# A hybrid RG-LRU and attention layer: where a modulation chunk stands in a step's DMA queue

## The chip, the cores and the metric

The kernel runs on the 8 cores of one Trainium2 chip. Each core owns 256 of the 2048 latent tokens and runs the same program on its own inputs, with no exchange between cores. The metric is the device time in microseconds of the slowest core.

## The reference, cut to what matters

One layer over 2048 latent tokens of width 1024 with 256 context tokens ahead of them. The parts that matter here:

```python
sh1, sc1, g1, sh2, sc2, g2 = split(silu(c) @ w_mod + b_mod, 6)   # w_mod: 1024 x 6144
h = rms_norm(x) * (1 + sc1) + sh1
xr, xg, q, k, v = split(h @ w_in)
xr = dwconv(xr)                                   # 4 taps
r, i = sigmoid(xr @ w_a + b_a), sigmoid(xr @ w_i + b_i)
a = exp(-8 * r * softplus(-lam)); u = sqrt(1 - a * a) * (i * xr)
y = scan(a, u, forward) + scan(a, u, backward)    # starts from the context's state
out = concat(norm(gelu(xg) * y), norm(attention(q, k, v))) @ w_out
x = x + g1 * out
x = x + g2 * conv_ffn(rms_norm(x) * (1 + sc2) + sh2)
return rms_norm(x)
```

The first two of the six vectors (shift and scale ahead of the first norm) are needed at the start. The other four (g1, sh2, sc2, g2), 4096 columns of `w_mod`, are needed only where the output projection is added to the residual.

## The kernel before, in words

Everything is f32; large products are split into three passes (hi by hi, hi by lo, lo by hi). A core's program has these stages: the first modulation chunks and the norm, the input projection of its own window, the windowed attention (to about 205 us in the profile), the recurrence (to about 437 us), the output projection, and the FFN (from about 477 us) with streamed weights.

The recurrence needs a state that comes through all blocks of the sequence, so a core also computes, for the seven blocks of 256 tokens that are not its own, a reduced chain: project, convolve, gate, scan. These are the seven steps j = 0 to 6 of the recurrence (`UNITS` = 7). Passes 0 and 1 are the context's, 2 and 3 (both in step 0) the core's own tokens in either direction, pass 4 + j the block j; `STEP_PASSES` says that step j runs the gates of pass j + 3, so of the block that the step ahead projected.

What the engines do in step j, each in program order, tied together by semaphores alone:

- TensorE (lines 1045 to 1067): `project_unit(j)` (96 matmuls, line 1004), which waits for the block's lo part, for the row of token norms and for the PSUM bank; `gate_products` of the step's pass (8 products, line 1035), which wait for the convolved block; `unit_row(j + 1)` (line 1720); and `modulate(j + 1)` (line 1015), the product of silu(c) with a chunk of 512 columns of `w_mod`. `modulate(0)` stands in step 0 ahead of that step's gates. Chunk n is read by `modulate(n)`, eight in all.
- ScalarE (lines 767 to 787): `cut_unit(j + 1)` (line 656, the block's hi part), the eight sigmoids (line 706), the norm row (line 663), then tanh, exp and square root with their table loads.
- VectorE (lines 1547 to 1573): `unit_lo(j + 1)` (line 1291), `take_unit(j)` (lines 1403 to 1406, waits for `project_unit(j)`), `gate_input` (line 1423, waits for the sigmoids), in steps 1 to 5 some work for the core's own tokens, `convolve(2 + j)` (lines 1325 to 1329), `input_scale`, `scan_input` and the scan (line 1451).
- SyncE (lines 470 to 486) issues the loads of the step, and waits at each for its buffer to be free. The chunk has one buffer of 2 MB, `wmod_rest`: chunk n + 1 may be loaded when `modulate(n)` has run. The blocks (1 MB) have two buffers; block j + 2 waits for `unit_lo(j)`. The gate weights (0.5 MB a pass) have three; pass p + 3 waits for the products of pass p. Waits and issues are done strictly in order, so a wait also holds back whatever stands behind it.

After step 6 SyncE waits for the last projection and issues the output weights and the FFN's stream.

Of the kernel before, what the change touches and what calls it, by code (L numbers as in the profile page):

```python
# [184 lines left out]
def build(nc, a, out):  # L185
    ctx = ExitStack()
    with ctx:
# [211 lines left out]
        with nc.Block() as block:  # L399
# [3 lines left out]
            def _(sp_q):  # L403
# [47 lines left out]
                def load_unit(j):  # L451

                    if j >= 2:
                        sp_q.wait_ge(s_ulo, CUT_PARTS + j - 2)
                    sp_q.dma_start(x_unit[j % 2][:], a["x_units"][j]).then_inc(s_x[j % 2], 16)

                def load_gates(p):

                    if p >= GATE_RING:
                        sp_q.wait_ge(s_g, 8 * (p - GATE_RING + 1))  # L460
                    sp_q.dma_start(gate_w[p % GATE_RING][:], a["gates"][PASSES[p][1]]).then_inc(s_gw[p % GATE_RING], 16)

                def load_mod2(i):

                    if i >= 1:
                        sp_q.wait_ge(s_mod2, i)
                    sp_q.dma_start(w_mod2[:], a["w_mod"][MOD1_CHUNKS + i]).then_inc(s_wm2, 16)
# [10 lines left out]
                for p in FIRST_PASSES:  # L478
                    load_gates(p + GATE_RING)
                for j in range(UNITS):  # L480
                    if j + 2 < UNITS:
                        load_unit(j + 2)
                    for p in STEP_PASSES[j]:
                        if p + GATE_RING < N_PASS:
                            load_gates(p + GATE_RING)
                    load_mod2(j + 1)


                sp_q.wait_ge(s_xr, UNITS)
# [64 lines left out]
            def _(act):  # L554
# [154 lines left out]
                def rate_tanh(p):  # L709

                    _, slot, n = PASSES[p]
                    r, _, t = buffers(p)
                    if p in SCALED:
                        act.wait_ge(s_rate, 1)
                        act.wait_ge(s_sig, 8 * p + RT)
                        for k in range(RT):
                            th = act.activation(t[:, k, 0:n], r[:, k, 0:n], ACT.Tanh, scale=rate_tanh_col[:, slot * RT + k:slot * RT + k + 1])
                        th.then_inc(s_tanh, 1)
                        return
                    act.wait_ge(s_s, RT * RATED[p])  # L720
                    act.activation(t[:, :, 0:n], r[:, :, 0:n], ACT.Tanh, scale=LRU_C / 2).then_inc(s_tanh, 1)

                def decays(passes):
                    for p in passes:
                        _, slot, n = PASSES[p]
                        r = buffers(p)[0]
                        act.wait_ge(s_tanh, p + 1)
                        if p in SCALED:
                            for k in range(RT):
                                e = act.activation(r[:, k, 0:n], r[:, k, 0:n], ACT.Exp, scale=rate_exp_col[:, slot * RT + k:slot * RT + k + 1])  # L730
                            e.then_inc(s_dec, 1)
                            continue
                        act.activation(r[:, :, 0:n], r[:, :, 0:n], ACT.Exp, scale=-LRU_C).then_inc(s_dec, 1)
                    for p in passes:
                        n = PASSES[p][2]
                        t = buffers(p)[2]
                        act.activation(t[:, :, 0:n], t[:, :, 0:n], ACT.Sqrt).then_inc(s_root, 1)
# [1117 lines left out]
```

## Time and profile before

| | us |
|---|---|
| median of 3 runs (lowest, highest) | 693.86 (688.43, 697.42) |
| the profiled execution's own time | 688.55 |
| its span, core 0, the slowest | 686.7 |
| spans of cores 1 to 7 | 672.7, 681.7, 680.4, 682.0, 673.7, 675.7, 685.5 |
| busy on core 0: TensorE, VectorE, ScalarE, GpSimd | 547.0, 475.4, 355.4, 156.9 |
| TensorE's mean granted clock, core 0 | 0.903 |

Spans run from a core's first to its last instruction; the execution's time is 1.85 us longer than the longest span. The profile shows core 0 unless another core is named. Its chain of work that ended last is followed back from the last instruction to what released each step; a transfer in that chain is time in which nothing but this transfer was waited for. "Granted clock" is the share of TensorE's full speed, 2.4 GHz, so 0.50 is 1.2 GHz. Starts of matmuls that follow each other tell their pace; a single one's duration also holds the time in the pipeline.

### The profile page before, as it was taken

How to read it: one execution, taken by the hardware profiler on the slowest of the kernel's cores; microseconds unless marked ns; L12 is line 12 of the kernel's file. 1: busy time of each engine (PE TensorE's matmuls, PEld its weight loads, DVE VectorE, ACT ScalarE, POOL GpSimd, SP SyncE). 2: the span in 40 equal slices, each digit the busy share in tenths (PEclk: the TensorE clock that was granted, in tenths of full speed). 3: DMA queues.
4: the chain of work that ended last, by engine and by line, in shares of the span. 5: the costliest groups of instructions: out<-in, count | busy, mean ns of one | idle time of the engine just before them, and what ended most of it. 6: DMA issues, size and time to landing. Idle time of an engine off the chain costs nothing.

```text
span 686.7 us, 9812 instructions; the slowest of 8 cores (672.7 to 686.7 us)
## 1 busy us (share of the span) xinstructions
PE 547.0 (80%) x3810; PEld 483.8 (70%) x3810; DVE 475.4 (69%) x863; ACT 355.4 (52%) x564; POOL 156.9 (23%) x73
## 2 busy tenths in 40 slices
PE   2667999759899639485595998744899999999993
PEld 1217999747788428284573886633899999999992
DVE  2499299486747972949678598797456666666664
ACT  3526663644559481835628368344555555555533
POOL 0060361530001000000000000050645555555510
PEclk9966999979999958897887999985899999999998
DMA  8997585860007151505314359030456655655501
GB/s 254 343 331 245 173 208 150 196 214 1 1 1 246 31 172 43 214 5 210 153 63 165 118 190 352 4 123 1 130 178 185 184 184 183 185 185 185 184 1 61
DMA packets 24974, 103.93 MB, mean 151 GB/s; under 512 B 2528, under 2 KB 6624, under 8 KB 21856
## 3 DMA queue, kind: packets, MB, share of 16 engines
q1 hardware_dynamic: 22912, 95.97, 42.8%
q10 hardware_dynamic: 2016, 7.34, 3.9%
q8 instruction: 30, 0.49, 0.3%
q14 instruction: 16, 0.13, 0.1%
HBM read 99.09 MB, written 1.05 MB: 146 GB/s over the span
## 4 chain that ended last, share of the span: by engine, by line
PE 55%; DVE 24%; DMA 10%; ACT 8%; issue 2%; SPq 0%; POOL 0%; DVEq 0%; ACTq 0%
PE psum L1126 18%; PE psum L1139 9%; PE psum L1004 9%; DMA wmod_rest<-in_w_mod 7%; PE psum L896 4%; PE psum L1035 3%; PE psum L1015 3%; DMA x_own<-in_x_own 3%; PE psum L982 2%; PE psum L961 2%; DVE x_own L1190 2%; DVE gated_input L1451 1%; DVE xc L1327 1%; PE psum L924 1%; DVE x L1639 1%
## 5 line engine op out<-in xcount | busy, mean ns | idle before, releaser
L546 POOL TENSOR_TENSOR stream_lo<-stream_raw,stream_hi 128x1024 fp32r<-128x1024 f32 x44 | 106.3, 2439 | 335.6 <-ACT stream_hi L795 335.6
L1126 PE MATMUL psum<-h_hi,stream_hi 128*128 128x258 f32 x352 | 101.8, 289 | 8.0 <-DVE h_lo L1678 7.9
L1126 PE MATMUL psum<-h_lo,stream_hi 128*128 128x258 f32 x352 | 100.8, 286 | 0.0
L1126 PE MATMUL psum<-h_hi,stream_lo 128*128 128x258 f32 x352 | 100.7, 286 | 0.0
L1695 DVE TENSOR_TENSOR act<-silu_gate,conv_val 128x256 f32<-128x256 f32 x22 | 43.5, 1975 | 53.9 <-ACT silu_gate L838 53.8
L1126 PEld LDWEIGHTS psum<-h_hi,stream_hi 128*128 128x128 f32 x352 | 67.8, 193 | 9.6 <-issue 8.6
L795 ACT ACTIVATE stream_hi<-stream_raw 128x1024 fp32r<-128x1024 f32 x66 | 67.1, 1051 | 11.8 <-PE psum L1139 11.3
L1126 PEld LDWEIGHTS psum<-h_lo,stream_hi 128*128 128x128 f32 x352 | 68.3, 194 | 0.0
L1126 PEld LDWEIGHTS psum<-h_hi,stream_lo 128*128 128x128 f32 x352 | 67.8, 193 | 0.0
L1004 PE MATMUL psum<-x_unit_hi,wxr_hi 128*128 128x256 f32 x224 | 65.8, 294 | 0.0
L1004 PE MATMUL psum<-x_unit_lo,wxr_hi 128*128 128x256 f32 x224 | 64.5, 288 | 0.0
L1004 PE MATMUL psum<-x_unit_hi,wxr_lo 128*128 128x256 f32 x224 | 64.3, 287 | 0.0
L1015 PE MATMUL psum<-wmod_rest,silu_c_for_rest 128*32 128x512 f32 x128 | 23.8, 882 | 45.1 <-DMA wmod_rest<-in_w_mod 45.1
L706 ACT ACTIVATE decay<-psum,par 128x256 f32<-128x256 f32 x36 | 15.5, 474 | 79.5 <-PE psum L1035 79.3
L1035 PE MATMUL psum<-xc,gate_w 128*128 128x256 f32 (+1 forms) x176 | 43.7, 400 | 12.3 <-ACT decay_own L706 5.3
L1139 PE MATMUL psum<-act_hi,stream_hi 128*128 128x256 f32 x176 | 50.3, 286 | 2.0 <-DVE act_lo L1702 2.0
L1004 PEld LDWEIGHTS psum<-x_unit_hi,wxr_hi 128*128 128x128 f32 x224 | 44.2, 197 | 9.0 <-issue 9.0
L1139 PE MATMUL psum<-act_lo,stream_hi 128*128 128x256 f32 x176 | 50.3, 286 | 0.0
L1139 PE MATMUL psum<-act_hi,stream_lo 128*128 128x256 f32 x176 | 50.1, 285 | 0.0
L518 POOL TENSOR_TENSOR win_lo<-win_raw,win_hi 128x1024 fp32r<-128x1024 f32 x14 | 34.3, 2457 | 59.2 <-ACT win_hi L580 59.2
L1035 PEld LDWEIGHTS psum<-xc,gate_w 128*128 128x128 f32 x176 | 31.3, 196 | 22.5 <-ACT decay_own L706 5.7
L1004 PEld LDWEIGHTS psum<-x_unit_lo,wxr_hi 128*128 128x128 f32 x224 | 44.3, 198 | 0.0
(297 smaller groups left out, 1429.1 us busy)
## 6 DMA issues: line engine op xcount, KB each, us to landing
stream_raw<-in_stream SPq DMA_DIRECT2D x66, 512.0 KB, 4.2
wmod_rest<-in_w_mod SPq DMA_DIRECT2D x8, 2048.0 KB, 8.9
win_raw<-in_w_in SPq DMA_DIRECT2D x14, 512.0 KB, 6.9
x_tokens<-in_x_tokens ACTq DMA_DIRECT2D x14, 512.0 KB, 6.2
x_unit<-in_x_units SPq DMA_DIRECT2D x7, 1024.0 KB, 10.6
wmod<-in_w_mod SPq DMA_DIRECT2D x3, 2048.0 KB, 28.1
gate_w<-in_gates SPq DMA_DIRECT2D x11, 512.0 KB, 4.9
x_own<-in_x_own SPq DMA_DIRECT2D x4, 1046.0 KB, 12.7
```

The source lines that it names most:

```text
L518: nc.gpsimd.tensor_tensor(win_lo[IN_SLOT[n]][:], win_raw[n % IN_RING][:], win_hi[IN_SLOT[n]][:].bitcast(F32), ALU.subtract).then_inc(s_win ...
L546: nc.gpsimd.tensor_tensor(s_lo[c][:], s_raw[raw_at(n)][:], s_hi[c][:].bitcast(F32), ALU.subtract).then_inc(s_slo["pool"], 1)
L706: act.activation((r, i)[gate][:, t, 0:n], psum[:, 4 + (8 * p + gt) % GATE_BANKS, 0:n], ACT.Sigmoid, bias=col("gate_b", slot * 2 * RT + gt) ...
L795: act.activation(s_hi[cut_at(n)][:], s_raw[raw_at(n)][:], ACT.Copy).then_inc(s_shi, 1)
L896: mm = pe.matmul(bank[:, 0:w.stop - w.start], w_part[n][:, kt, :], x_part[:, kt, w], start=(kt == 0 and w_part is win_hi and x_part is xw_ ...
L961: tp = pe.transpose(dst, prob[c % 2][:, b * P:(b + 1) * P], ident[:])
L1004: mm = pe.matmul(bank, w_part[:, t, kt, :], x_part[j % 2][:, kt, :], start=(kt == 0 and w_part is wxr_hi and x_part is x_hi), stop=(kt == ...
L1015: mm = pe.matmul(psum[at:at + STRIP, 7, :], silu_rest[:, first:first + STRIP], w_mod2[:, kt, :], start=(j == 0 and kt < STRIPS), stop=(j = ...
L1035: pe.matmul(psum[:, 4 + (8 * p + gt) % GATE_BANKS, 0:n], gate_w[p % GATE_RING][:, gt, :], xc[q % 2][:, t, 0:n], start=True, stop=True).the ...
L1126: mm = pe.matmul(psum[:, bank, 0:EXT], w_part[c][:, kt, :], x_part[:, kt, :], start=(kt == 0 and w_part is s_hi and x_part is h2_hi), stop ...
L1139: mm = pe.matmul(dst, w_part[c][:, m, :], x_part[j % 2][:], start=(j == 0 and i == 0 and m % 2 == 0), stop=(j == FT - 1 and i == 2 and m % ...
L1695: v.did(dve.tensor_tensor(act32[j % 2][:], silu_g[j % 2][:], acc_v[j % 2][:], ALU.mult))
```

## The change

In each step the issue of the next modulation chunk moves from the end of SyncE's list to its head, ahead of the block's load and the gate weights' loads. Its own wait (for `modulate(j)`) goes with it. No instruction is added or taken away on any engine, and no buffer changes.

```diff
                 for j in range(UNITS):
+                    load_mod2(j + 1)
                     if j + 2 < UNITS:
                         load_unit(j + 2)
                     for p in STEP_PASSES[j]:
                         if p + GATE_RING < N_PASS:
                             load_gates(p + GATE_RING)
-                    load_mod2(j + 1)
```

`load_mod2(i)`, `load_unit(j)` and `load_gates(p)` are the three helpers above it:

```python
def load_unit(j):
    if j >= 2:
        sp_q.wait_ge(s_ulo, CUT_PARTS + j - 2)
    sp_q.dma_start(x_unit[j % 2][:], a["x_units"][j]).then_inc(s_x[j % 2], 16)
def load_gates(p):
    if p >= GATE_RING:
        sp_q.wait_ge(s_g, 8 * (p - GATE_RING + 1))
    sp_q.dma_start(gate_w[p % GATE_RING][:], a["gates"][PASSES[p][1]]).then_inc(s_gw[p % GATE_RING], 16)
def load_mod2(i):
    if i >= 1:
        sp_q.wait_ge(s_mod2, i)
    sp_q.dma_start(w_mod2[:], a["w_mod"][MOD1_CHUNKS + i]).then_inc(s_wm2, 16)
```

## Rows read from the trace of the kernel before

**Rows 1.** The page, chain that ended last: share of the span by engine, line or transfer.

```profile
PE psum L1126 18%; PE psum L1139 9%; PE psum L1004 9%; DMA wmod_rest<-in_w_mod 7%; PE psum L896 4%; PE psum L1035 3%; PE psum L1015 3%; DMA x_own<-in_x_own 3%; PE psum L982 2%; PE psum L961 2%; DVE x_own L1190 2%; DVE gated_input L1451 1%; DVE xc L1327 1%; PE psum L924 1%; DVE x L1639 1%
```

**Rows 2.** The chain in order of time (start us, us, what), recurrence steps, core 0.

```profile
246.70 11.17 DMA wmod_rest<-in_w_mod
257.92 3.64 PE psum L1015 x16
261.56 12.73 PE psum L1004 x96
```

**Rows 3.** Timeline of SyncE's DMA issues, 185 to 440 us (merged issues: first start, stretch).

```profile
235.03 11.62 SPq L461 DMA_DIRECT2D gate_w<-in_gates  x2
...
247.18 0.43 SPq L455 DMA_DIRECT2D x_unit<-in_x_units  x1
...
364.20 29.96 SPq L467 DMA_DIRECT2D wmod_rest<-in_w_mod  x3
```

**Rows 4.** DMA issue to landing: later chunks, recurrence blocks, then the page's first chunks.

```profile
DMA to landing us min/median/max: 8.0/8.9/11.2
...
DMA to landing us min/median/max: 7.0/11.0/13.1
...
wmod<-in_w_mod SPq DMA_DIRECT2D x3, 2048.0 KB, 28.1
```

**Rows 5.** Waits of VectorE, 261.66 to 406.5 us, core 0 (total us, times, longest).

```profile
DVE xr_unit L1403 <- PE psum L1004: 31.4, 5, 12.7
DVE gated_input L1423 <- ACT gated_input L706: 8.8, 4, 2.7
```

**Rows 6.** Timeline of VectorE, recurrence steps, core 0 (idle before and releaser in brackets).

```profile
259.37 2.29 DVE L1291 TENSOR_TENSOR x_unit_lo<-x_unit,x_unit_hi 128x2048 fp32r<-128x2048 f32 x1 [0.30 <-ACT x_unit_hi L656]
274.33 0.17 DVE L1403 COPY xr_unit<-xr_halo 128x8 f32<-128x8 f32 x1 [12.67 <-PE psum L1004]
...
278.63 1.23 DVE L1423 TENSOR_TENSOR gated_input<-gated_input,xc 128x1024 f32<-128x1024 f32 x1 [0.84 <-ACT gated_input L706]
...
303.20 0.17 DVE L1403 COPY xr_unit<-xr_halo 128x8 f32<-128x8 f32 x1 [8.68 <-PE psum L1004]
...
388.00 0.17 DVE L1403 COPY xr_unit<-xr_halo 128x8 f32<-128x8 f32 x1 [4.28 <-PE psum L1004]
...
406.49 0.17 DVE L1403 COPY xr_unit<-xr_halo 128x8 f32<-128x8 f32 x1
```

**Rows 7.** Timeline of TensorE: later chunks, gates, row, and two matmuls after a wait.

```profile
226.71 1.92 PE L1015 MATMUL psum<-wmod_rest,silu_c_for_rest 128*32 128x512 f32 x16
...
241.63 4.67 PE L1035 MATMUL psum<-xc,gate_w 128*128 128x258 f32 x10 [5.32 <-ACT decay_own L706]
...
320.49 0.41 PE L1004 MATMUL psum<-x_unit_hi,wxr_hi 128*128 128x256 f32 x1
...
320.92 0.41 PE L1004 MATMUL psum<-x_unit_hi,wxr_lo 128*128 128x256 f32 x1
...
391.31 0.60 PE L1720 MATMUL psum<-ident,unit_token_rstd 128*128 128x128 f32 x4
391.84 1.92 PE L1015 MATMUL psum<-wmod_rest,silu_c_for_rest 128*32 128x512 f32 x16
...
405.32 3.67 PE L1035 MATMUL psum<-xc,gate_w 128*128 128x256 f32 x16
```

**Rows 8.** Windows: busy us (count) of PE, PEld, DVE, ACT, POOL; granted clock; DMA share; GB/s.

```profile
234.30:236.30 2.00, 2.00 (x8) 1.32 (x8) 1.97 (x5) 1.16 (x3) 0.00 (x0) 1.00 0.23 33
...
241.60:246.10 4.50, 4.47 (x11) 3.55 (x12) 1.43 (x4) 2.62 (x6) 0.00 (x0) 0.50 0.00 0
...
393.80:405.50 11.70, 11.70 (x97) 11.70 (x98) 11.49 (x23) 6.96 (x10) 0.00 (x0) 1.00 0.49 181
```

**Rows 9.** Timeline of ScalarE, 258 to 408 us, core 0: the cut of block 3.

```profile
287.65 1.90 ACT L656 ACTIVATE x_unit_hi<-x_unit 128x2048 fp32r<-128x2048 f32 x1
```

**Rows 10.** Waits of VectorE, 240 to 412 us, core 7.

```profile
DVE xr_unit L1403 <- PE psum L1004: 29.0, 5, 11.0
```

## The prediction

> **What bounds the kernel now.** I read the chain of waits by share first: two thirds of the span are TensorE lines of the FFN and the projections, which the change doesn't touch, and one transfer holds 7%, the chunk `wmod_rest` [rows 1]; 7% of 686.7 us is some 48 us. The chain in order of time says where: in the recurrence the path runs chunk (11.17 us), `modulate` (3.64), `project_unit` (12.73) [rows 2], and round again; the pattern stands there five times, the last with the chunk issued at 364.20 us [rows 3]. SyncE's issues say why [rows 3]: the gate weights stand ahead of the chunk, and their merged row (235.03, lasting 11.62) ends at 246.65, when step 0's last products are done. The chunk goes out then, and `modulate` is the next thing TensorE wants. So the whole way to landing, 8.0 to 11.2 us [rows 4], is open. The block goes out right behind the chunk (247.18) [rows 3], so it never made the chunk late.
>
> The next bound is read from VectorE. Between 261.66 us, where it has cut block 2 (259.37 + 2.29), and 406.49, where it takes block 6 [rows 6], it idles 31.4 us for `project_unit` and 8.8 for the sigmoids behind it [rows 5]: 40.2 of 144.8 us. Its own work ends the gain where TensorE's waits would allow more.
>
> **The change, part by part.** Eight loads of the chunk are issued. The first stands ahead of the loop. Those of steps 5 and 6 have nothing left ahead of them (block 7 and passes 11 and 12 don't exist) and aren't moved in effect; they show what the change does to the rest. Their row merges three issues from 364.20 [rows 3], and no chunk wait stands ahead of `modulate(6)`: it follows the norm row (391.31 + 0.60) at 391.84 and takes 1.92 us [rows 7]. So five loads move, each past one block (1 MB) and one gate load (0.5 MB; in step 0 two).
>
> *The chunk.* Chunk 1 can go out when `modulate(0)` ends, 226.71 + 1.92 = 228.6 us [rows 7], and with the longest landing seen, 11.2 [rows 4], is there at 239.8, ahead of the row that ends step 0 at about 247.0. In the later steps project, gates and row lie between one `modulate` and the next: 11.7 [rows 8] + 3.67 + 0.60 [rows 7] = 16.0 us, against 8.0 to 11.2. All five waits go.
>
> *What takes over, step 1.* TensorE leaves step 0's gates at 1.2 GHz (granted clock 0.50 [rows 8], after a wait of 5.32 us [rows 7]). `modulate(1)` then costs between 1.92 [rows 7] and 3.64 [rows 2], the projection between 11.7 [rows 8] and 12.73 [rows 2]; the low clock makes me take the dear ends: 247.0 + 3.64 + 12.73 = 263.4 us. VectorE is ready at 261.66, bound by ScalarE and itself, so it waits 1.7 us in place of 12.67, and behind that 0.84 as now [rows 6]. With the cheap ends it waits nothing.
>
> *Steps 2 to 6.* TensorE needs 16.0 + 1.92 = 17.9 us a step. VectorE from 303.20 to 406.49 [rows 6] has 103.3 us less the waits left, 40.2 − 12.67 − 0.84 − 8.68 = 18.0: 85.3 us in four steps, 21.3 each. So VectorE becomes the bound and its waits there vanish. Only step 5 is shorter, 406.49 − 388.00 [rows 6] less about 2.65 (the largest sigmoid wait [rows 5]), 15.8 us; block 6's projection starts as it begins and needs 11.7. VectorE keeps 1.7 + 0.84, so the gain on core 0 is 40.2 − 2.5 = 37.7 us.
>
> *The moved-past loads.* Block 3 was issued at 247.18 [rows 3]; now it waits for `modulate(1)`, so goes at about 250.7, lands 7.0 to 13.1 us later [rows 4], so by 263.8, and is wanted by `cut_unit(3)`, which stands at 287.65 [rows 9] and comes forward with step 1 by 274.33 − 263.4 = 10.9 us [rows 6], to 276.7. Cost nothing: the cover is step 1's work on ScalarE; without it, whatever a landing exceeds 26 us (276.7 − 250.7) by would delay ScalarE's and VectorE's chain. Block 2 now waits until 228.6 and is wanted before VectorE's cut at 259.37 [rows 6]. Gate weights wait for the same products as before, and are wanted three passes later: nothing. In step 0 SyncE now stands at `modulate(0)` with block 2 and two gate loads behind it; that wait ends at 228.6, ahead of the first products. GpSimd and ScalarE's queue pass nothing.
>
> *Transfers beside compute.* Chunks now land during projections. In 393.80 to 405.50 one does, DMA share 0.49, and the projection still takes 11.7 us at granted clock 1.00 [rows 8]: nothing.
>
> *The tail.* From 406.49 VectorE's chain runs as before. SyncE's wait for the last projection ends some 4 us ahead of VectorE (15.8 − 11.7), so the output weights are no later. Neither gain nor loss.
>
> **Sum.** Core 0: 686.7 − 37.7 = 649.0. Core 7 had 685.5, but waited only 29.0 us for projections [rows 10]; with the same 8.8 and 2.5 left it gains 35.3 and ends at 650.2, now the slowest. With the 1.85 us between span and time: 652.1, a gain of 36.4 on the execution's own 688.55. That execution lies 5.3 under the median of the runs (693.86) and at their lowest; by the median it would be 657.4. I take 654.
>
> **Rivals.**
>
> *The clock stays low; slower than before.* With VectorE the slower, TensorE waits for it in every step, 21.3 − 17.9 = 3.4 us in all, in two or three pieces. After 5.32 us of waiting the clock was 0.50 [rows 7, 8]. At 1.2 GHz matmuls start 0.215 us apart ((320.92 − 320.49) / 2 [rows 7]), so the projection is 96 × 0.215 = 20.6 us, sixteen gate matmuls 16 × 4.67 / 10 = 7.5 [rows 7], with row and chunk 32.5 a step: block 6 is taken at 250.7 + 20.6 + 5 × 32.5 = 434 in place of 406.5, so 716 us. It decides from (406.5 − 263.4) / 5 = 28.6 us a step. With half the work at 1.2 GHz a step is 25.2, block 6 at 393, time 675. Against it: in 234.30 to 236.30, behind a shorter gap, the clock was 1.00 [rows 8], and the gaps to come are shorter than 5.32. The Trainium skill, "TensorE: Matmul & The Clock Gate", section "HAM oscillation — how this bites in real kernels", says that TensorE idling between tiles falls to its half clock and starts the next tile cold. By that rule the gain is a bit larger where the old waits did so, as in the 3.64 of [rows 2], and lost where the new waits do it too. Chance: all 3%, half 8%.
>
> *The chunk is still late.* If eight cores' loads fell together and a chunk took 28.1 us, as the first three did [rows 4], a round would be 28.1 + 3.64 = 31.7. Six rounds, from 228.6 to the 393.8 where `modulate(6)` ends, took 165.1: 25 us more, 714. It decides beyond 165.1 / 6 − 3.64 = 23.9 us; the later chunks never passed 11.2. Chance 2%.
>
> *The block is late instead.* Held behind the chunk's wait and its 2 MB, it could keep VectorE waiting some 2 us in each of five steps: 664. The cover of 13 us (276.7 − 263.8) speaks against it. Chance 3%.
>
> *No effect.* If the chunk could not go out earlier (its buffer busy up to the gates), time 689 to 694. `modulate` is its only reader, and the chunk of step 6's `modulate` shows the early issue. Chance 6%.
>
> **How the numbers follow.** My forecast has 78%. Its own spread: all 40.2 us gone from the lowest run, 688.43, is 648, with 2 us for the scatter of a median 646; 35.3 from the highest, 697.42, is 662. To leave out no more than 2 in 10 I reach towards the half-clock case: 646 to 670. Two per cent, about what a measurement tells from no change, is 14 us: faster 78 + 8 + 3 = 89%, within 6%, slower 3 + 2 = 5%.
>
> **What the profile after would show.** Right: `wmod_rest` gone from the chain; TensorE's idle time ahead of line 1015 near zero; chunk issues right behind each `modulate`; VectorE's waits at line 1403 down from 31.4 us to 2 or 3, and the chain through VectorE's lines from about 262 us; TensorE waiting for `unit_lo` and the convolution; 406.49 become about 369. Wrong: a granted clock under 0.9 in steps 2 to 5 (the clock), landings past 16 us (the chunk), `cut_unit` waiting for a transfer (the block), or VectorE idle with TensorE warm, which would mean a dependency I missed.

## The result, and the profile after

The changed kernel takes 655.8 us (median of 4 runs, 655.18 to 656.54) against 695.64 for the kernel before (4 runs, 688.43 to 732.39): a ratio of 0.946, interval 0.938 to 0.954 (the ratio is taken without the run of 732.39). The execution that was profiled took 656.23, with a span of 654.4 on core 0, again the slowest. Against the profiled execution of before (688.55) that is 32.3 us; the forecast's own sum for this step was 36.4.

The chain that ended last, by engine and then by line, of the changed kernel:

```profile
PE 46%; DVE 33%; ACT 10%; issue 6%; DMA 3%; POOL 0%; SPq 0%; DVEq 0%; ACTq 0%
PE psum L1126 20%; PE psum L1139 10%; PE psum L896 4%; DVE xc L1327 3%; DMA x_own<-in_x_own 3%; DVE gated_input L1451 2%; PE psum L1035 2%; PE psum L982 2%; PE psum L961 2%; DVE x_own L1190 2%; DVE scan_input L1437 1%; DVE xr_unit L1406 1%; DVE xc L1329 1%; PE psum L1081 1%; PE psum L924 1%
```

Against [rows 1] the chunk (7%), its `modulate` (line 1015, 3%) and the projection (line 1004, 9%) are gone from the list; VectorE's convolution (lines 1327, 1329), scan (1451) and the work around them (1406, 1437) take their place. The FFN's two lines, 1126 and 1139, rose from 18% and 9% to 20% and 10%: partly because the whole is shorter (18% of 686.7 us would be 19% of 654.4), but not only, as will be seen.

SyncE's DMA issues of the changed kernel, start and length in us (compare [rows 3]):

```profile
227.54 0.33 SPq L467 DMA_DIRECT2D wmod_rest<-in_w_mod  x1
227.91 0.43 SPq L455 DMA_DIRECT2D x_unit<-in_x_units  x1
233.87 11.62 SPq L461 DMA_DIRECT2D gate_w<-in_gates  x2
247.90 0.33 SPq L467 DMA_DIRECT2D wmod_rest<-in_w_mod  x1
```

and the chunk's own page in the changed kernel (what the engine that uses it waited for, us and times; then issue to landing):

```profile
its engine sat idle before it (us, times) until:
  issue: 5.8, 20
DMA to landing us min/median/max: 9.2/10.5/11.6
```

Chunk 1 now leaves at 227.54, behind `modulate(0)`, and no longer at 246.70. The gate weights still wait for step 0's products, until about 245.5, but nothing urgent stands behind them. No matmul of `modulate` waits for a transfer any more; the only idle time ahead of it is its own issue.

TensorE's timeline of the changed kernel, `modulate(1)` and the gates of three steps (in brackets the idle time before and who ended it):

```profile
245.91 1.92 PE L1015 MATMUL psum<-wmod_rest,silu_c_for_rest 128*32 128x512 f32 x16
...
259.38 3.95 PE L1035 MATMUL psum<-xc,gate_w 128*128 128x256 f32 x16
...
298.81 3.75 PE L1035 MATMUL psum<-xc,gate_w 128*128 128x256 f32 x16 [3.02 <-DVE xc L1329]
...
320.64 5.41 PE L1035 MATMUL psum<-xc,gate_w 128*128 128x256 f32 x16 [2.36 <-DVE xc L1329]
```

and VectorE's timeline of the changed kernel, the lo part of block 2 and `take_unit` of blocks 1, 2 and 6 (compare [rows 6]):

```profile
258.34 2.29 DVE L1291 TENSOR_TENSOR x_unit_lo<-x_unit,x_unit_hi 128x2048 fp32r<-128x2048 f32 x1 [0.42 <-ACT x_unit_hi L656]
260.55 0.17 DVE L1403 COPY xr_unit<-xr_halo 128x8 f32<-128x8 f32 x1
...
279.68 0.17 DVE L1403 COPY xr_unit<-xr_halo 128x8 f32<-128x8 f32 x1
...
364.75 0.17 DVE L1403 COPY xr_unit<-xr_halo 128x8 f32<-128x8 f32 x1
```

The roles have changed over. TensorE now waits for VectorE's convolution; VectorE's rows carry no bracket at line 1403, and between 260.63 and 364.75 it idles for nothing that another engine gives. The stretch of the recurrence, in both kernels (busy us and count of PE, PEld, DVE, ACT, POOL; granted clock; DMA share; GB/s), first before:

```profile
261.66:406.49 144.83, 110.61 (x764) 92.17 (x764) 102.77 (x184) 69.12 (x117) 0.00 (x0) 0.86 0.32 124
```

then after:

```profile
260.63:364.75 104.12, 93.95 (x681) 79.83 (x684) 102.17 (x184) 72.00 (x123) 0.00 (x0) 0.98 0.47 158
```

VectorE's 184 instructions need the same 102 us in both; the stretch shrank by 40.7 us, which is all of its idle time but 2 us. That is the gain. Block 6 is taken 41.7 us earlier (364.75 for 406.49), 1.0 of it from ahead of this stretch.

From block 6 on, part is given back. First rows of the last addition of the FFN (line 1707; duration in ns, first and last start in us) on core 0, before:

```profile
L1707 DVE SCALAR_TENSOR_TENSOR x_ext<-psum,mod_rest,x x8: 476/477/485, 672.0 to 674.8; 128x256 f32<-128x256 f32 x8
```

and after:

```profile
L1707 DVE SCALAR_TENSOR_TENSOR x_ext<-psum,mod_rest,x x8: 475/476/485, 639.3 to 642.1; 128x256 f32<-128x256 f32 x8
```

From block 6 to this row it was 672.0 − 406.5 = 265.5 us before and is 639.3 − 364.75 = 274.5 now (the "tail" below). The account closes: 41.7 gained, 9.0 given back, 0.4 lost behind that row, 32.3 in all. Where the 9.0 us went is in the FFN's windows of the changed kernel (columns as above), two stretches of 40 us on core 0:

```profile
500.00:540.00 40.00, 40.00 (x302) 40.00 (x301) 23.28 (x34) 19.18 (x26) 19.68 (x9) 0.81 0.54 167
545.00:585.00 40.00, 40.00 (x337) 40.00 (x336) 26.61 (x38) 20.54 (x28) 20.88 (x9) 1.00 0.60 184
```

and the first of them on core 4:

```profile
500.00:540.00 40.00, 40.00 (x338) 40.00 (x337) 26.42 (x37) 21.38 (x29) 23.03 (x10) 1.00 0.56 177
```

TensorE is busy throughout in all three. On core 0 the granted clock is 0.81 in the FFN until 545.3 us, and 302 matmuls run in 40 us; on core 4, and on core 0 later, it is 1.00, and 337 or 338 run. More windows of core 0 show where the low clock begins and ends:

```profile
379.20:384.60 5.40, 5.40 (x27) 4.69 (x26) 4.92 (x14) 4.11 (x6) 0.00 (x0) 1.00 1.01 374
384.80:396.00 11.20, 9.64 (x37) 7.77 (x36) 8.99 (x18) 5.35 (x8) 0.00 (x0) 0.81 0.13 52
440.60:545.20 104.60, 103.40 (x776) 103.21 (x775) 58.97 (x88) 49.48 (x67) 52.64 (x22) 0.81 0.52 161
545.50:585.00 39.50, 39.50 (x333) 39.50 (x332) 26.11 (x37) 20.54 (x28) 20.88 (x9) 1.00 0.60 184
```

It begins at 384.7, 20 us behind block 6's taking, and lasts 160.6 us to 545.3, with two spells at 0.50 inside (396.1 to 399.5 and 416.6 to 440.5); 105 us of it fall on the FFN. At the low pace these lose 105 × (1 − 302 / 337) = 10.9 us, an estimate. Cores 0 to 3, 6 and 7 have that stretch (tails 273.8 to 274.5), cores 4 and 5 don't (263.0 and 263.2): they had theirs from 253 to 413 us, over the recurrence, and it was over when the FFN began at some 433. Before, no core had one (tails 261.3 to 265.7; the longer of these, on cores 0 and 3, hold a spell of 3.4 us at 0.50 in the FFN that cores 1 and 2 lack). That part of the result wasn't foreseen, and several of the experiments are about it.

### The profile page after: what moved, and what is told of

It is laid out like the page before. It is cut to its first block, busy times and chain, and to the rows that moved or that the text cites. A ratio compares the mean times of both kernels' runs of the same rounds, so it can differ in the third digit from the quotient of the medians.

```text
span 654.4 us, 9812 instructions; the slowest of 8 cores (642.1 to 654.4 us)
## 1 busy us (share of the span) xinstructions
PE 556.1 (85%) x3810; PEld 497.2 (76%) x3810; DVE 472.6 (72%) x863; ACT 355.9 (54%) x564; POOL 155.8 (24%) x73
## 4 chain that ended last, share of the span: by engine, by line
PE 46%; DVE 33%; ACT 10%; issue 6%; DMA 3%; POOL 0%; SPq 0%; DVEq 0%; ACTq 0%
PE psum L1126 20%; PE psum L1139 10%; PE psum L896 4%; DVE xc L1327 3%; DMA x_own<-in_x_own 3%; DVE gated_input L1451 2%; PE psum L1035 2%; PE psum L982 2%; PE psum L961 2%; DVE x_own L1190 2%; DVE scan_input L1437 1%; DVE xr_unit L1406 1%; DVE xc L1329 1%; PE psum L1081 1%; PE psum L924 1%
## 5 line engine op out<-in xcount | busy, mean ns | idle before, releaser
L1126 PE MATMUL psum<-h_hi,stream_hi 128*128 128x258 f32 x352 | 105.3, 299 | 8.0 <-DVE h_lo L1678 7.9
L1126 PE MATMUL psum<-h_lo,stream_hi 128*128 128x258 f32 x352 | 104.5, 297 | 0.0
L1126 PE MATMUL psum<-h_hi,stream_lo 128*128 128x258 f32 x352 | 104.4, 297 | 0.0
L1126 PEld LDWEIGHTS psum<-h_hi,stream_hi 128*128 128x128 f32 x352 | 72.9, 207 | 9.6 <-issue 8.6
L1126 PEld LDWEIGHTS psum<-h_lo,stream_hi 128*128 128x128 f32 x352 | 73.3, 208 | 0.0
L1126 PEld LDWEIGHTS psum<-h_hi,stream_lo 128*128 128x128 f32 x352 | 73.0, 207 | 0.0
L1035 PE MATMUL psum<-xc,gate_w 128*128 128x256 f32 (+1 forms) x176 | 47.8, 429 | 19.7 <-DVE xc L1329 6.6
L1035 PEld LDWEIGHTS psum<-xc,gate_w 128*128 128x128 f32 x176 | 34.7, 214 | 30.8 <-issue 12.0
L1004 PEld LDWEIGHTS psum<-x_unit_hi,wxr_lo 128*128 128x128 f32 x224 | 42.9, 192 | 0.0
L831 ACT ACTIVATE conv_val<-psum,par 128x256 f32<-128x256 f32 x22 | 12.4, 565 | 53.0 <-PE psum L1126 53.0
```

What stands on the lines that cost most here:

```text
L1004: mm = pe.matmul(bank, w_part[:, t, kt, :], x_part[j % 2][:, kt, :], start=(kt == 0 and w_part is wxr_hi and x_part is x_hi), stop=(kt == ...
L1035: pe.matmul(psum[:, 4 + (8 * p + gt) % GATE_BANKS, 0:n], gate_w[p % GATE_RING][:, gt, :], xc[q % 2][:, t, 0:n], start=True, stop=True).the ...
L1126: mm = pe.matmul(psum[:, bank, 0:EXT], w_part[c][:, kt, :], x_part[:, kt, :], start=(kt == 0 and w_part is s_hi and x_part is h2_hi), stop ...
```

## The experiments

My theory of the gain: the chunk waited behind the gate weights' wait and nothing else, the transfer itself is hidden wherever the issue is early, and VectorE's own work sets the pace that is left. Its rivals: the block's place matters too; the 2 MB transfers still cost by running beside compute; TensorE still sets the pace. Of the 9.0 us there are two explanations: the change causes the 0.81 stretch by making the cores' work denser or more aligned, or the stretch is a matter of the execution, whatever the kernel. A table of what the profiles showed stands behind the last experiment; "recurrence" there is block 1's `take_unit` to block 6's.

**The change once more** (the diff is that of the change).

> The changed kernel once more, as the yardstick of the runs beside it, and to see whether the clock of the FFN repeats. Theory (VectorE bounds the recurrence now, and part of the gain is given back in the FFN where the granted clock was 0.81 for some 100 us): about 656 us, the FFN again at 0.81 on some of the cores, absent on others. Rival (the FFN's low clock was an accident of one execution): 645 to 650 us with the FFN at 1.00 on all cores.

651.56 us (648.83 to 652.1), ratio 0.9445, interval 0.942 to 0.947. The recurrence takes 104.2 us on all eight cores, the forecast's mechanism again. In the FFN it is the other way round from the result above: cores 4 to 7 are at 0.81 for 73 us, until 512 (tail 270.3), cores 0 to 3 at full clock (265.2). The stretch began earlier here, at 353 us, so less of it falls on the FFN. Windows of this run, FFN, core 0:

```profile
440.00:500.00 60.00, 58.14 (x474) 57.97 (x473) 35.53 (x51) 32.01 (x43) 34.33 (x14) 0.97 0.55 164
```

and core 4:

```profile
440.00:500.00 60.00, 58.83 (x442) 58.64 (x441) 32.78 (x50) 29.97 (x40) 29.84 (x13) 0.81 0.53 158
```

So the same program shows the stretch on other cores, and with another part of it in the FFN, in another execution. The 4 us between this run and the result have their place there and not in the change.

**Block ahead of the chunk, gate weights last** (the edit against the changed kernel).

```diff
-                    load_mod2(j + 1)
                     if j + 2 < UNITS:
                         load_unit(j + 2)
+                    load_mod2(j + 1)
                     for p in STEP_PASSES[j]:
```

> Only the gate weights are put behind the chunk; the block stays ahead of it. Theory (it is the gate weights' wait for the step's products that held the chunk back, and the block's load costs the chunk 2 to 3 us of landing at most, which is covered): the same time as with the chunk first, within 2 us. Rival (the chunk's place ahead of the block matters, by the 1 MB that would go out first or by the wait for the lo part): 5 us or more slower than with the chunk first.

652.15 us (647.72 to 652.96), ratio 0.944, interval 0.940 to 0.948; recurrence 104.2 on all cores. The block's place ahead of the chunk or behind it is worth nothing. All of the gain is the chunk's escape from the gate weights' wait.

**One load of the chunk.** Chunks 1 to 7 aren't loaded; each `modulate` multiplies chunk 0 again.

```diff
                     if i >= 1:
-                        sp_q.wait_ge(s_mod2, i)
+                        return
                     sp_q.dma_start(w_mod2[:], ...)
...
-                    pe.wait_ge(s_wm2, 16 * (j + 1))
+                    pe.wait_ge(s_wm2, 16)
```

> Leaves out the loads of chunks 1 to 7; modulate reads chunk 0 each time, so 14 MB less is moved in the recurrence and nothing waits for a chunk. Theory (with the chunk first its transfer is wholly hidden): the same time as with the chunk first, within 2 us. Rival (the chunks' transfers still cost something, by a wait or by slowing other work beside them): 5 us or more faster.

647.34 us (647.26 to 648.58), ratio 0.9396, interval 0.938 to 0.942. The window of the recurrence, core 0:

```profile
261.00:365.00 104.00, 93.85 (x677) 80.19 (x676) 102.12 (x182) 70.92 (x120) 0.00 (x0) 0.98 0.15 52
```

The DMA share falls from 0.47 to 0.15, and TensorE's and VectorE's busy times stay (93.95 and 102.17 above); the recurrence takes 104.2 us as with all loads. So 14 MB less of transfer change nothing in it: the chunk is hidden in full. The run is 4.2 us shorter than the changed kernel beside it, and its profile shows no core with the long 0.81 stretch (tails 265.2 to 265.5). Its other three runs show none in the cores' mean clocks either (0.918 and more on every core). Whether the missing loads kept the clock up stays open: the runs of 648.83 and 647.72 of the two experiments above were as short with all loads.

**Work added to VectorE: is it the pace?** Eight reductions of 1.2 us, two each in steps 1 to 4, whose results nobody reads. (In this edit and those below, declarations of buffers, counters and semaphores are left out.)

```diff
+                    for _ in range({1: 2, 2: 2, 3: 2, 4: 2}.get(j, 0)):
+                        dve.reduce_max(filler[:, fills[0]:fills[0] + 1], wxr_hi[:, 0].bitcast(F32).rearrange("p k n -> p (k n)"), AX_X)
+                        fills[0] += 1
```

> The changed kernel with two more reductions of 128x1024 on VectorE, about 1.1 us each, at the end of steps 1 to 4: 8 in all, some 8.8 us. Theory (VectorE has no wait left there and sets the pace): 7 to 9 us slower than with the chunk first. Rival (TensorE sets the pace, VectorE has slack): under 2 us slower.

657.84 us (656.84 to 658.19), ratio 0.9542; the recurrence takes 113.2 us on every core, 9.0 more. Timeline of VectorE, step 1:

```profile
277.84 2.34 DVE L1577 TENSOR_REDUCE filler<-wxr_hi 128x1 f32<-128x1024 f32 x2
280.10 2.28 DVE L1292 TENSOR_TENSOR x_unit_lo<-x_unit,x_unit_hi 128x2048 fp32r<-128x2048 f32 x1
```

What follows a pair starts 280.10 − 277.84 = 2.26 us after it; four pairs are 9.0, and all of it appears in the time. VectorE has no slack left, as the forecast had it. The whole run is 6.3 us longer than the changed kernel beside it, and not 9.0, as no core has the long 0.81 stretch (longest tail 266.7).

**Work taken from VectorE, by GpSimd.** The lo part of blocks 2 to 6 (2.29 us each on VectorE) is computed by GpSimd, which is idle in the recurrence.

```diff
+                pool.wait_ge(s_ulo, CUT_PARTS + 1)
+                for j in range(2, UNITS):
+                    pool.wait_ge(s_uhi, CUT_PARTS + j)
+                    nc.gpsimd.tensor_tensor(x_lo[j % 2][:], x_unit[j % 2][:], x_hi[j % 2][:].bitcast(F32), ALU.subtract).then_inc(s_ulo, 1)
...
-                    if 2 <= j + 1 < UNITS:
-                        unit_lo(j + 1)
                     take_unit(j)
```

> The changed kernel with the lo parts of blocks 2 to 6 (2.29 us each on VectorE) made by GpSimd, idle in the recurrence, at about 4.9 us each (twice its 2.44 us for half the size). Theory (VectorE sets the pace, TensorE has 3 us of slack a step): 8 to 11 us faster in the recurrence, about 646 us unless the FFN's clock takes it back. Rival (TensorE or ScalarE is just behind VectorE): 0 to 4 us.

A miss: 659.74 us (659.19 to 660.27), ratio 0.9523, and a recurrence of 116.7 us, 12.5 longer. Timelines of this kernel on core 3, GpSimd:

```profile
274.41 5.11 POOL L544 TENSOR_TENSOR x_unit_lo<-x_unit,x_unit_hi 128x2048 fp32r<-128x2048 f32 x1 [11.91 <-ACT x_unit_hi L660]
...
296.33 4.67 POOL L544 TENSOR_TENSOR x_unit_lo<-x_unit,x_unit_hi 128x2048 fp32r<-128x2048 f32 x1 [16.81 <-ACT x_unit_hi L660]
```

and VectorE:

```profile
275.07 5.53 DVE L1441 TENSOR_TENSOR scan_input<-scan_input,gated_input 128x1024 f32<-128x1024 f32 x1
...
296.17 5.63 DVE L1329 TENSOR_SCALAR xc<-xr_unit,par,conv_bias_unit 128x256 f32<-128x256 f32 x4
...
308.09 1.23 DVE L1441 TENSOR_TENSOR scan_input<-scan_input,gated_input 128x1024 f32<-128x1024 f32 x1
```

The same addition takes 1.23 us with GpSimd idle and 5.53 beside its subtraction, ending at 280.60 about 1.1 us after it (274.41 + 5.11 = 279.52); the four convolution pieces take 5.63 for 1.39. The instruction is drawn long, without a wait in brackets: VectorE stood still inside it for some 4.3 us. The Trainium skill, "SBUF — State Buffer", section "SBUF: two separate sides", says that GpSimd and some VectorE instructions share one port pair, locked for a whole instruction, so that the loser stops instead of slowing down. The trace agrees: 4.3 us added beside subtractions of 4.67 and 5.11. All five subtractions do this: on core 3 five instructions of VectorE are drawn 3.3 to 4.3 us longer, 20.3 us together, and four lo parts are saved in the recurrence (that of block 2 stands ahead of it), 9.2 us. That is 11.1 of the 12.5 us; VectorE's waits in it are another 1.1, 0.9 of them for the sigmoids.

**More of the same kind on GpSimd**: beside the lo parts, a sum and two products for the core's own tokens, which VectorE had in steps 3 and 5. The edit beside that of the experiment before, cut to step 3's two:

```diff
+                    if j == 4:
+                        pool.wait_ge(s_own, 1)
+                        g.did(nc.gpsimd.tensor_tensor(xg[:], xg[:], mix_sq[:], ALU.add))
+                        g.settle()
+                        nc.gpsimd.tensor_tensor(u_own[0][:], xg[:], gel[:], ALU.mult).then_inc(s_ownp, 1)
...
-                        v.did(dve.tensor_tensor(xg[:], xg[:], mix_sq[:], ALU.add))
-                        v.settle()
-                        v.did(dve.tensor_tensor(u_own[0][:], xg[:], gel[:], ALU.mult))
```

> As the lo parts on GpSimd, and three products and sums for the core's own tokens of steps 3 and 5 (1.23 us each on VectorE) too. Theory: VectorE's step 3 falls by 2.5 us and step 5 by 1.2, but TensorE's 17.9 us a step is near, so 1 to 4 us beyond the lo parts alone: 642 to 646 us. Rival (TensorE is the bound once the lo parts are gone): no gain over them.

A miss too: 668.06 us (666.74 to 682.18), ratio 0.9651; recurrence 119.0, where a step down from the 116.7 of the lo parts alone was expected. In step 3 VectorE's first convolution row and three of GpSimd's instructions run together (VectorE, core 4):

```profile
294.59 9.81 DVE L1339 TENSOR_SCALAR xc<-xr_unit,par,conv_bias_unit 128x256 f32<-128x256 f32 x4
```

9.81 us for 1.39: the three, 4.57 + 2.41 + 2.35, hold it one after the other. Cores 4 and 5 also had the 0.81 stretch in the FFN (273.4 against 261.1 to 267.1 on the others).

**Work taken from VectorE, by ScalarE.** The first of the four taps in steps 2 to 5.

```diff
+                    if 2 <= j <= 5:
+                        q = 2 + j
+                        act.wait_ge(s_xev, 2 * j + 2)
+                        act.wait_ge(s_ix, LAST_PASS_OF[q - 2] + 1)
+                        for t in range(RT):
+                            tap = col("taps", ((q - 1) * RT + t) * TAPS)
+                            first = act.activation(xc[q % 2][:, t, 0:UNIT], xr_unit[q % 2][:, t, 0:UNIT], ACT.Identity, bias=cb_unit[:, t:t + 1], scale=tap)
+                        first.then_inc(s_tap0, 1)
...
-                    for j in range(TAPS):
+                    given = 4 <= q <= 7
+                    if given:
+                        dve.wait_ge(s_tap0, q - 3)
+                    for j in range(given, TAPS):
                         convolve_tap(q, j)
```

> The changed kernel with the first of the four taps of the convolution in steps 2 to 5 made by ScalarE (which idles about 7 us of a 21 us step) in place of VectorE (1.38 us each). Theory (VectorE sets the pace, and ScalarE, unlike GpSimd, does not hold VectorE up): from the take of block 1 to the take of block 6 4 to 5.5 us shorter than the 104.2 us of the changed kernel, and the run as much faster. Rival (ScalarE's extra 1.7 us a step delays the decays, which VectorE then waits for): under 2 us gained, or slower.

651.2 us (649.06 to 659.86), ratio 0.9395, interval 0.932 to 0.947, on a chip where the changed kernel itself (run beside it) took 654.71 (654.59 to 656.89). Five of its six runs lie between 649.06 and 653.03, below all six of the changed kernel; the sixth is the profiled one, in which cores 2 and 3 were at 0.81 ahead of the recurrence as well. The recurrence takes 99.1 us on cores 0 and 1 (99.3 to 100.6 on the others). ScalarE's row of the moved tap, core 0:

```profile
287.23 2.08 ACT L788 ACTIVATE xc<-xr_unit,conv_bias_unit,par 128x256 f32<-128x256 f32 x4
```

and the recurrence's window, core 0:

```profile
263.90:363.00 99.10, 91.37 (x672) 78.21 (x672) 96.87 (x168) 78.97 (x137) 0.00 (x0) 1.00 0.45 162
```

VectorE has 96.87 us of work in place of 102.17, and the stretch is 5.1 us shorter: microsecond for microsecond. In these five runs this version beats both kernels, by moving work off the engine that sets the pace after the change.

**The changed kernel again, on that chip** (the diff is that of the change).

> The changed kernel beside it, as the yardstick. Recurrence 104.2 us again; the run 647 to 656 us by how many pairs of cores lose clock in the FFN.

654.71 us, ratio 0.9461, interval 0.939 to 0.953. Cores 0 and 1 are at 0.81 in the FFN (tails 274.4 and 274.5); the other six had a stretch earlier, in the recurrence (105.1 to 105.5 us there in place of 104.2), and have tails of 262.7 to 264.7; theirs ended at 413 to 423 us, ahead of the FFN. Cores 4 and 5 had one ahead of the recurrence too, and entered it some 9 us late (block 0 taken at 244.6 and 245.4, at 233.7 to 236.6 on the others). In the recurrence the low clock costs 1 us, as TensorE has slack there; in the FFN some 10.

**Cores aligned, without the gain.** Does the alignment of the cores bring on the 0.81 stretch? In the changed kernel they reach block 6 within 3 us of each other, 361.9 to 364.8; before, 395.6 to 406.5. The kernel before gets 45 reductions on VectorE, so that the cores march together while TensorE still waits.

```diff
+                    for _ in range({0: 14, 1: 10, 2: 6, 3: 7, 4: 8}.get(j, 0)):
+                        dve.reduce_max(filler[:, fills[0]:fills[0] + 1], wxr_hi[:, 0].bitcast(F32).rearrange("p k n -> p (k n)"), AX_X)
+                        fills[0] += 1
```

> The kernel before, with 45 reductions on VectorE spread over steps 0 to 4 (about 1.1 us each), more than VectorE waited there, so that VectorE sets the pace on all cores and they come to the FFN nearly together, while TensorE idles more than in the kernel before. Theory A (the FFN's granted clock falls to 0.81 where many cores begin it together): low clock for tens of us of the FFN on most cores; from the take of block 6 to the first residual sum of the FFN (L1403 to L1707) 270 to 275 us, as after the change. Theory B (it falls because the recurrence ahead of it is denser on TensorE): clock 1.00 in the FFN on most cores, 261 to 266 us, as on the better cores before. The whole run 695 to 715 us either way.

699.48 us (697.7 to 717.6), ratio 1.0102, interval 1.007 to 1.013. The cores take block 6 within 1.6 us of each other (412.9 to 414.5), and no core has the long stretch (tails 265.6 to 266.5). In this profile alignment alone didn't bring it. Two of its other eight runs show it in the mean clocks: cores 0 and 1 at 0.866 and 0.865 in that of 703.4 us, cores 0 to 3 at 0.810 to 0.834 in that of 717.6, against 0.890 and more elsewhere.

**The kernel before, twice more** (no edit).

> The kernel before once more, for the clock of its FFN on all eight cores. Theory (the stretches of some 60 to 100 us at a granted clock of 0.81 come to pairs of cores by execution, whatever the kernel): some pair at 0.81 for 60 us or more in one of the two looks. Rival (they come with the changed kernel's denser recurrence): 1.00 from some 25 us into the FFN on all cores, as in the first look at the kernel before.

> A third look at the kernel before, to the same question and with the same expectations.

700.64 us for the first, 692.06 for the second (median of two). The profile of the second shows no such stretch; its other run, of 694.62 us, has mean clocks of 0.862 and 0.868 on cores 2 and 3. The first shows the stretch in the kernel before, on cores 6 and 7 alone (mean clocks 0.870 and 0.872; all the other cores of these two runs 0.897 to 0.914): tails of 274.5 us on both, 261.3 to 266.0 on the others. FFN of this run, core 6:

```profile
520.00:540.00 20.00, 20.00 (x152) 20.00 (x151) 11.96 (x17) 8.79 (x12) 10.27 (x5) 0.81 0.49 162
```

and core 0 at the same time:

```profile
520.00:540.00 20.00, 20.00 (x169) 20.00 (x169) 14.23 (x18) 9.47 (x14) 11.72 (x5) 1.00 0.57 182
```

So the change isn't needed for it. How often it comes can be read from the mean clocks of all runs, profiled or not, as both cores of a pair with a stretch stand some 0.02 to 0.1 under cores without one. On the chip of the first four experiments the kernel before has none in 7 runs, the changed order (chunk first or block first) has one in 6 of 8, and the kernels with one chunk load and with VectorE filled have none in 4 each. On the chip of the first tap 9 of 11 runs of the kernel before have one, and all 6 of the changed kernel. On that of the GpSimd experiments it is 1 of 16 for the kernel before, none of 4 with the lo part on GpSimd, and all 7 with lo and own. So the chip matters; on the first of these chips the changed order has it more often than the kernel before, and that the change raises its frequency is suggested there, not shown.

| profiled run | recurrence, us | cores at 0.81 for long in the FFN (until, us) | tail there | tail of the others |
|---|---|---|---|---|
| before | 127.8 to 132.2 | none | | 261.3 to 265.7 |
| after | 104.2 (4, 5: 105.2) | 0 to 3, 6, 7 (545) | 273.8 to 274.5 | 263.0, 263.2 |
| the change once more | 104.2 | 4 to 7 (512) | 270.2 to 270.4 | 265.1 to 265.3 |
| block first | 104.2 | 4, 5 (513) | 270.3, 270.5 | 265.2 to 265.6 |
| one chunk load | 104.2 | none | | 265.2 to 265.5 |
| VectorE filled | 113.2 | none | | 262.8 to 266.7 |
| lo on GpSimd | 116.4 to 116.8 | none | | 264.0 to 266.9 |
| lo and own on GpSimd | 118.9 to 119.9 | 4, 5 (572) | 273.4 | 261.1 to 267.1 |
| first tap on ScalarE | 99.1 to 100.6 | 2, 3 (551) | 273.4 | 264.8 to 266.9 |
| the change again | 104.2 (2 to 7: 105.1 to 105.5) | 0, 1 (544) | 274.4, 274.5 | 262.7 to 264.7 |
| before, filled | 139.0 to 139.3 | none | | 265.6 to 266.5 |
| before again | 128.0 to 138.0 | 6, 7 (589) | 274.5 | 261.3 to 266.0 |
| before, third | 128.2 to 135.6 | none | | 261.2 to 265.6 |

## Why the prediction held, and where it did not

The forecast was 654 (646 to 670); the result, 655.8, lies 1.8 above. Its mechanism in the recurrence was the right one; of its terms, step 1 and core 7 were put too dear, and the tail, put at nothing, cost 9.0 us.

**The chunk: right.** All five waits went; landings took 9.2 to 11.6 us, a little longer than the 8.0 to 11.2 seen before, and stayed under the 16.0 of cover. Chunk 1 left at 227.54, forecast 228.6. With one load in place of eight the recurrence is no shorter, so "nothing" for the transfers beside compute is shown too.

**What takes over, step 1: mis-sized.** I took the dear ends, 3.64 and 12.73 us, and had VectorE wait 1.7 + 0.84 us. Measured: 1.92 for `modulate(1)`, 259.38 − 247.77 = 11.6 for the projection, the cheap ends, so it was through at 259.4 instead of 263.4, ahead of VectorE's 260.55, and nothing was waited for. The granted clock was 0.50 up to 245 in the changed kernel too, and 1.00 from 246 on; before, it was back at 1.00 from 246.8, fell to 0.50 at 250.2 while TensorE stood still for the chunk, and rose at 263.9. So the dear durations of [rows 2] belonged to the 11 us of standing still that the change took away, and not to step 0's gates, as I had it. The term was 2.5 us; it measured 0.

**Steps 2 to 6: right.** VectorE's pace was put at 85.3 us for four steps, 21.3 each, from block 2's to block 6's taking; it took 364.75 − 279.68 = 85.1 (the steps themselves 26.7, 21.8, 20.7 and 15.9). Step 5 alone was put at 15.8 and took 15.9. That VectorE is the bound is shown from both sides: 9.0 us of work added cost 9.0, and with 5.3 us taken away the stretch is 5.1 shorter. The gain to block 6 was forecast as 37.7 and measured 40.7, with 1.0 more from ahead of it.

**The moved-past loads: right.** Block 3 left at 248.27, landings took 11.2 to 13.6 us, so it was there by 261.9; `cut_unit(3)` stood at 272.92, with 11.0 us to spare (13 were forecast). With the block put first nothing changed.

**Core 7: mis-sized.** It was to be the slowest, with a gain of 35.3. It took block 6 at 363.95 instead of 405.32, 41.4 earlier, since its waits vanished as on core 0 (29.0 and 8.8 us, none of them left) and step 0 began 2.7 us earlier. With VectorE the bound, all cores needed 104 to 105 us, and the spread of 11 us between them is gone.

**The tail: wrong.** "Neither gain nor loss" was worked out for the loads and for VectorE's chain, and no row was read for the clock in the FFN: I took it that 265.5 us would stay since nothing of that stage was edited. It grew by 9.0 us on core 0 and 8.4 on core 7, by the 0.81 stretch. Without it the execution would have come near 656.2 − 9.0 = 647, an estimate; one chunk load gave 647.34, and the shortest runs with all loads are 647.72 and 648.83. That the total came out near all the same is luck. Core 0's span was forecast as 649.0; a gain of 4.0 and a loss of 9.4 that were not forecast make it 654.4. Of the 5.4 us between, 1.2 for core 7 and 1.9 that I had gone from 652.1 towards the median of before cover 3.1, and neither had anything to do with the tail.

**The rivals.** A late chunk, a late block and no effect are ruled out by the rows above. The clock rival named the wrong place and level. It wanted 1.2 GHz in the recurrence behind TensorE's new, shorter waits: behind 3.02 us the clock stayed at 1.00 and the gates took 3.75, against 3.67 in [rows 7]; behind 2.36 us it fell to 0.50 (1.2 GHz) from 321.0 to 324.4 us, and they took 5.41. The Trainium skill, "TensorE: Matmul & The Clock Gate", section "HAM oscillation — how this bites in real kernels", which the prediction cites, tells of such a cold start behind idle time between tiles; the trace agrees in one of these two cases, and VectorE covered that one. My sign "a granted clock under 0.9 in steps 2 to 5" did appear, on cores 4 and 5 (0.81 from 261 to 365 us), and meant only 1 us there: a sign on an engine with slack doesn't tell against a forecast. The clock that cost was 0.81 in the FFN, where TensorE has no slack.

## What to carry to other kernels

In a queue that waits in order, put what is wanted next ahead of every wait that ends later than its own; the price of the wrong order is the whole landing, round after round, and the next bound is read from the other engine's idle rows: a busy sum without its waits gave 85.3 us where 85.1 came. When a wait goes, durations measured right behind it go too, so take the ones of the same work without the wait. And a stage that isn't edited still needs its clock row read on all cores, in more than one execution, before its cost is put at nothing.

## What the runs showed of the hardware that I had not expected

**Stretches at a granted clock of 0.81.** That is 1.95 GHz, between the two levels of 1.2 and 2.4 GHz. In seven of the thirteen profiled executions of the table they came in neighbouring pairs of cores, (0, 1), (2, 3), (4, 5), (6, 7), starting and ending within some 1 us of each other in a pair, often in several pairs. There are 36 of them, counted by core (in two profiles a pair had two), and wherever one began (65 to 67 us, 253 to 264, 353 to 354, 382 to 389, 411 or 428), it lasted 158 to 163 us from start to end: 129 to 158 us of that at 0.81, the rest in spells at 0.50, nothing at 1.00. So what one costs depends on where its 160 us fall: in the recurrence after the change 1 us (105.2 for 104.2), in the FFN 5 to 13, 5 where it began at 353 and 73 us of it were left for the FFN. Matmuls in the FFN then run at 302 / 337 = 0.90 of their pace, not 0.81. The Trainium skill, "TensorE: Matmul & The Clock Gate", section "Seeing it yourself", speaks of a current limiter that takes a whole die to 13/16 of the clock and holds it while the load lasts. The level agrees (0.81). The extent doesn't in these runs: after the change cores 6 and 7 ran at 0.81 in the FFN while 4 and 5 of the same die ran at 1.00, and core 0's clock came back to 1.00 at 545.3 us with its FFN as dense as before, 40.00 us of 40 busy on either side. What starts a stretch stays open: it is seen in both kernels, not in every execution, and the profile of the filled kernel before, with its cores aligned, had none. All four profiles with the changed order and nothing else edited (after, once more, block first, again) have one in the FFN, and one of three of the kernel before; the changed order with VectorE filled, with one chunk load or with the lo part on GpSimd has none. Whether the change makes it more frequent is open, as said above the table.

**GpSimd stops VectorE.** A subtraction of 128x2048 on GpSimd takes 4.5 to 5.2 us, twice VectorE's 2.29, and the VectorE instruction that meets it from its start is drawn 4.2 to 4.3 us longer (5.53 for 1.23, 5.63 for 1.39), also where it is a mere row of `tensor_scalar`. An idle GpSimd was no help to a busy VectorE in these two edits; an idle ScalarE was: 2.08 us on ScalarE took 1.39 from VectorE.
